# Float32 expert weights on halves of the array's columns, token rows picked on chip, and a new order of loads, gates and fillers in a two-layer encoder

## The chip, the core and the metric

The kernel runs on one core of one Trainium2 chip. The metric is the device time of one execution in microseconds. Before the change three runs took 2182.93, 2183.04 and 2193.12 us; the median is 2183.04 us. The engines are TensorE (PE, matrix products), VectorE (DVE), ScalarE (ACT), GpSimd (POOL) and SyncE (SP, which here only issues transfers).

## What is computed

512 tokens of width 1024 pass two layers. All tensors are float32.

```python
for layer in range(DEPTH):                      # 2
    if layer % 2 == 0:                          # 12 heads of 64 on an 8 x 64 grid, window 8 x 16
        proj = x @ na_w_in; tok = neighbourhood_attention(q, k, v, rpb)
    else:                                       # 4 heads of 192, bidirectional, chunkwise
        proj = x @ ml_w_in; tok = mlstm_mixer(proj, conv, gates, norm)
    mixed = concatenate([tok, memory_attention(q_mem, mem_k, mem_v)])
    x = layer_norm(ALPHA * x + mixed @ w_out[layer])
    # top-1 of 4 groups, then top-2 of its 8 experts:
    # h = silu(xblk @ w1[e]) * (xblk @ w3[e]); y = h @ w2[e]   (1024 -> 512 -> 1024, 32 experts)
    x = layer_norm(ALPHA * x + hierarchical_moe(x, ...))
```

## The kernel before, in words

The kernel is written engine by engine, with semaphores between them; the order on each engine is the order of the code, and no scheduler changes it. Both layers go through the same stages: x is turned (`transposed_x`), the input projection runs over chunks of 256 output columns (10 in the first layer, 13 in the second), then attention (in the second layer only the four memory heads, then `mlstm`), the output projection in four chunks, the first norm, the routing, the experts and the second norm with the sum of each token's two results.

Products of the projections use float16 in two parts: a chunk is loaded as float32 into one of two places in AREA, ScalarE writes the high part (`chunk_high_part`, L1045), VectorE the rest (`chunk_low_part`, L1323), and TensorE sums three products (L609). SyncE loads chunk n once chunk n-2 is converted (`load_chunk`, L914).

The copies of v: the first layer's attention reads v in windows of 32 grid columns. SyncE stores v (`v_rows`, L967), waits for it, and reads it back in eight copies (L973), in its queue between the loads of the sixth and the seventh weight chunk.

The experts. The 512 tokens with two picks each are laid out in blocks of 64 rows; an expert has at least one block. The first layer has 32 blocks here, the second 36. Behind the routing, GpSimd scatters the token numbers to `slot_token` in memory (L1881), reads the table back and gathers each block's rows from `x_rows` (L1899). An expert's weights are three pieces of 2 MB (w1, w3, w2). SyncE loads each into one of three staging places (L925, L928); ScalarE writes the high part (`high_part`, L1076) and VectorE the low part (`low_part`, L1404 to L1412) into one of two sets of places; TensorE multiplies. The rows of a block are its high and its low parts side by side, 128 stationary columns, so that the results lie in the upper and the lower 64 partitions: 32 products of 512 columns for w1 and w3 (L844), 16 transposes of the next block's rows (L825), 8 of h (L856), and 16 products for w2 (L865). ScalarE moves the upper halves, VectorE adds the lower ones. SyncE stores the result (L936) ahead of the loads of the expert three further on. Each engine loops over the experts and, inside, over an expert's blocks, with counts that it reads from `blk_i`.

The first five pieces are converted during the output projection (`EARLY`); `norm1` finishes three tiles on VectorE (L1419, L1421) and one with GpSimd; the result is split once more into two parts (L1220, L1796) for `x_rows`.

The second layer's gates are 16 columns of its seventh chunk. ScalarE and VectorE make log f (L1168, L1170, L1495) after the projection, TensorE turns them to rows after the attention (L725), VectorE scans the rows (L1523, L1529), TensorE turns two of them back (L731). `mlstm` then loops over four heads: the broadcast rows (L745), the scores of head h (L751), and the sums of head h-1 (L765), whose results VectorE normalises (L1551 to L1580). `keep_busy` (L555) issues products whose result nobody reads.

## Time and profile before

| what | value |
|---|---|
| median of three runs | 2183.04 us |
| lowest and highest | 2182.93 and 2193.12 us |
| span of the profiled execution | 2166.3 us |
| median over that span | 16.7 us |
| PE busy | 1572.9 us (73%) |
| DVE busy | 1599.4 us (74%) |
| ACT busy | 1264.6 us (58%) |
| POOL busy | 226.2 us (10%) |
| mean granted TensorE clock | 0.838 |
| transfers | 508.62 MB, mean 235 GB/s |
| expert weight loads | 192 of 2048 KB |
| zeros stored at the start | 8 of 512 KB |

The span of the profiled execution runs from its first to its last instruction; of that execution no other time is given, so the timed runs' median stands beside it with what lies around the span. "Busy" is the time in which an engine works on an instruction; a float32 product counts as two instructions of TensorE in the records. The granted clock is a share of 2.4 GHz and has two levels, 1.2 and 2.4 GHz; 0.838 is a mean over the span. The share of the transfer engines (DMA) is the mean over 16 of them. A name such as RING or AREA is a region of on-chip memory, with `out<-in`; L and a number is a line of the kernel. `x32` is a number of instructions, and what stands in brackets is the idle time of the engine just before, with what ended it.

### The profile page before, as it was taken

To read this page: it belongs to the slowest core of one execution; us is meant where nothing else is said; L and a number is where in the kernel's file an instruction comes from. 1 tells how busy PE (TensorE), PEld (TensorE's weight loads), DVE (VectorE), ACT (ScalarE), POOL (GpSimd) and SP (SyncE) were. 2 spreads that over 40 slices of the span, in tenths; PEclk is the share of its full clock that TensorE was granted. 3 is DMA by queue.
4 is the path that set the end of the run, shared out by engine and by line. 5 is a ranking of instruction groups with operands and counts; after the bars stand their busy time and mean duration, and the time that the engine had idled before them with its cause. 6 is when DMAs were issued, how large, how long until landed. Compare 5 with 4: busy or idle time off the path is not lost.

```text
span 2166.3 us, 27575 instructions
## 1 busy us (share of the span) xinstructions
PE 1572.9 (73%) x8892; PEld 830.5 (38%) x8893; DVE 1599.4 (74%) x1700; ACT 1264.6 (58%) x1402; POOL 226.2 (10%) x242
## 2 busy tenths in 40 slices
PE   6969893777777676774998798827777676777771
PEld 5626671333333333332476346613333333333330
DVE  2327894899999999966933447937999998797945
ACT  2215552778888888863433213426888887786842
POOL 1400012000000001003001000120000000000003
PEclk8989996888888888886998579958888888888885
DMA  9340182799999999954331003527899999797923
GB/s 288 109 136 5 42 329 88 276 358 361 362 358 357 361 355 360 361 185 129 118 101 40 1 0 138 236 93 262 331 357 361 358 359 357 253 361 259 356 104 126
DMA packets 122516, 508.62 MB, mean 235 GB/s; under 512 B 21828, under 2 KB 55136, under 8 KB 106080
## 3 DMA queue, kind: packets, MB, share of 16 engines
q1 hardware_dynamic: 111552, 472.71, 60.5%
q0 software_dynamic: 10912, 35.20, 5.2%
q8 instruction: 34, 0.56, 0.1%
q14 instruction: 18, 0.15, 0.0%
HBM read 477.45 MB, written 30.45 MB: 234 GB/s over the span
## 4 chain that ended last, share of the span: by engine, by line
DVE 33%; PE 23%; issue 18%; ACT 10%; DMA 9%; DVEq 3%; SPq 1%; POOL 1%; ACTq 1%; POOLq 0%
DVE RING L1412 13%; PE PS L609 10%; ACT RING L1076 6%; DMA RING<-in_moe_w 5%; PE PS L844 3%; DVE AREA L1692 2%; PE PS L751 2%; PE PS L865 2%; DMA AREA<-in_na_w_in 2%; DVE AREA L1704 2%; DVE AREA L1708 2%; DVE AREA L1699 2%; ACT AREA L1254 2%; PE PS L856 2%; DVEq L482 1%
## 5 line engine op out<-in xcount | busy, mean ns | idle before, releaser
L1412 DVE SCALAR_TENSOR_TENSOR RING<-RING 128x2048 f16<-128x2048 f32 (+1 forms) x384 | 789.1, 2110 | 59.8 <-ACT RING L1076 59.7
L1076 ACT ACTIVATE RING<-RING 128x2048 f16<-128x2048 f32 (+1 forms) x384 | 649.6, 1758 | 55.4 <-DMA RING<-in_moe_w 49.7
L844 PE MATMUL PS<-RING,AREA 128*128 128x512 f16 x2176 | 485.1, 382 | 2.7 <-ACT AREA L1233 2.7
L865 PE MATMUL PS<-RING,AREA 128*128 128x512 f16 x1088 | 383.8, 530 | 49.9 <-issue 49.9
L844 PEld LDWEIGHTS PS<-RING,AREA 128*128 128x128 f16 x2176 | 213.4, 98 | 263.1 <-issue 9.0
L856 PE MATMUL PS<-const,AREA 64*128 64x64 f16 x544 | 35.7, 220 | 302.5 <-DVE AREA L1708 302.5
L865 PEld LDWEIGHTS PS<-RING,AREA 128*128 128x128 f16 x1088 | 133.4, 127 | 276.8 <-issue 244.3
L609 PE MATMUL PS<-RING,XT 128*128 128x256 f16 (+1 forms) x1728 | 188.0, 272 | 12.9 <-DVE RING L1323 9.8
L609 PEld LDWEIGHTS PS<-RING,XT 128*128 128x128 f16 x1728 | 164.4, 99 | 36.9 <-DVE RING L1323 12.4
L609 PE MATMUL PS<-XT,RING 128*128 128x512 f16 x672 | 147.8, 383 | 23.4 <-DVE RING L1323 20.7
L1895 POOL COPY idx_now<-slot_tab 64x1 int32 (+1 forms) x70 | 38.2, 546 | 1094.6 <-PE PS L825 1086.1
L1323 DVE SCALAR_TENSOR_TENSOR RING<-AREA,RING 128x2048 f16<-128x2048 f32 (+1 forms) x31 | 75.2, 2424 | 96.3 <-ACT RING L1045 94.5
L856 PEld LDWEIGHTS PS<-const,AREA 64*128 64x128 f16 x544 | 27.5, 112 | 308.8 <-issue 308.8
L1699 DVE TENSOR_TENSOR AREA<-PS,AREA 64x512 f32<-64x512 f32 x68 | 46.1, 677 | 129.9 <-ACT AREA L1252 129.7
L1252 ACT ACTIVATE AREA<-PS 64x512 f32<-64x512 f32 x136 | 76.8, 587 | 60.2 <-PE PS L844 60.1
L1260 ACT ACTIVATE AREA<-PS 128x512 f16<-128x512 f16 x68 | 40.6, 597 | 114.2 <-PE PS L856 114.2
L609 PEld LDWEIGHTS PS<-XT,RING 128*128 128x128 f16 x672 | 65.9, 98 | 104.2 <-DVE RING L1323 24.1
L1233 ACT ACTIVATE AREA<-PS 128x1024 f16<-128x1024 f16 x70 | 71.6, 1023 | 54.2 <-PE PS L825 52.6
L1045 ACT ACTIVATE RING<-AREA 128x2048 f16<-128x2048 f32 (+1 forms) x31 | 59.2, 1910 | 73.0 <-DMA AREA<-in_na_w_in 46.8
L1241 ACT ACTIVATE AREA<-PS 64x1024 f32<-64x1024 f32 x70 | 71.4, 1021 | 49.9 <-DMA y_rows<-AREA 27.9
L1692 DVE TENSOR_TENSOR AREA<-PS,AREA 64x1024 f32<-64x1024 f32 x70 | 84.6, 1208 | 16.0 <-ACT AREA L1241 16.0
L825 PE MATMUL PS<-const,AREA 64*128 64x64 f16 x1120 | 45.4, 192 | 59.3 <-DMA AREA<-x_rows,idx_now 59.3
(222 smaller groups left out, 1726.2 us busy)
## 6 DMA issues: line engine op xcount, KB each, us to landing
RING<-in_moe_w SPq DMA_DIRECT2D x192, 2048.0 KB, 9.4
y_rows<-AREA SPq DMA_DIRECT2D x70, 256.0 KB, 9.0
AREA<-in_ml_w_in SPq DMA_DIRECT2D x12, 1024.0 KB, 5.3
AREA<-in_na_w_in SPq DMA_DIRECT2D x10, 1024.0 KB, 13.1
AREA<-in_w_out SPq DMA_DIRECT2D x8, 1024.0 KB, 8.0
y_rows<-RING POOLq DMA_DIRECT2D x8, 512.0 KB, 13.7
x_rows<-RING POOLq DMA_DIRECT2D x2, 2048.0 KB, 7.4
RING<-v_rows SPq DMA_DIRECT2D x8, 384.0 KB
```

The source lines that it names most:

```text
L609: mm = nc.tensor.matmul(out, x[:, a, k, :], w[:, b, k, :], start=(k == 0 and n == 0), stop=(k == KT - 1 and n == 2))
L844: mm = nc.tensor.matmul(PS[:, bank, :], xgT[:, k, :], parts[q][piece][:, a, k * FE:(k + 1) * FE], start=(k == 0 and a == 0), stop=(k == KT ...
L856: mm = nc.tensor.transpose(bank[:, k * P + a * CAP:k * P + (a + 1) * CAP], h_parts[:, a, k * P:(k + 1) * P], ident16[0:CAP, 0:CAP])
L865: mm = nc.tensor.matmul(PS[:, 4 + c, :], hT[:, k, :], parts[q][2][:, a, k * D + c * FE:k * D + (c + 1) * FE], start=(k == 0 and a == 0), s ...
L1076: nc.scalar.activation(parts[q][piece][:, 0, lo:hi], staged[piece][:, lo:hi], ACT.Copy, scale=W_SCALE).then_inc(w_high[l], 1)
L1233: nc.scalar.activation(xgT.rearrange("p k s -> p (k s)"), PS[:, 0, :].bitcast(F16), ACT.Copy)\
L1241: nc.scalar.activation(y_blk.rearrange("p (a b) -> p a b", b=512), PS[CAP:P, 4:6, :], ACT.Copy)\
L1252: nc.scalar.activation(dst, PS[CAP:P, bank, :], ACT.Copy).then_inc(upper[l], 1)
L1323: nc.vector.scalar_tensor_tensor(out=chunk_parts(l, n)[:, 1], in0=chunk_staged(l, n), scalar=W_SCALE, in1=chunk_parts(l, n)[:, 0], op0=ALU ...
L1412: ins = nc.vector.scalar_tensor_tensor(out=low[:, lo:hi], in0=staged[piece][:, lo:hi], scalar=W_SCALE, in1=high[:, lo:hi], op0=ALU.mult, o ...
L1692: nc.vector.tensor_tensor(y_v, PS[0:CAP, 4:6, :], y_v, ALU.add).then_inc(y_ready[l], 1)
L1699: nc.vector.tensor_tensor(hs, PS[0:CAP, 1, :], hs, ALU.add).then_inc(h1_summed[l], 1)
```

## The change

- **Experts in float32.** Weight pieces are multiplied as they are loaded. There are nine places of 2 MB (`piece_slot`; one of them is XT), so three experts; an expert's piece is reloaded when the last block that used it has been multiplied (`reload`). The 64 rows of a block are 64 stationary columns, and each half of the output columns is written to its own 64 partitions of the result bank, so in its own half of the array's columns.
- **Row picks on chip.** XH holds the normalised tokens in two float16 parts. VectorE compares the destinations with 64 places (`select`), TensorE multiplies the resulting 0/1 matrix with XH (`gather_rows`), two blocks ahead; ScalarE copies the rows, TensorE turns them, VectorE applies the norm's gain and shift by partition (`turned_out`). `x_rows`, `slot_token` and their transfers go. ScalarE copies and stores a block's result in three classes of places.
- **First norm.** The norm writes (x - mean) / deviation only, tiles 0 and 2 on ScalarE and 1 and 3 on VectorE; gain and shift follow where XT is drained and, for the residual, in `affine`.
- **Loads.** The first weight chunk is issued before the memory; GpSimd's zeros wait for the early loads; v goes to its windows in 16 copies on chip; the output projection's third chunk is loaded before the attention's end.
- **Gates.** log f, the row transposes, the scans and the column transposes stand inside the second layer's projection; GpSimd's product of `o_gate` waits for the first masked rows of the mLSTM.
- **mLSTM.** The sums of head h-1 stand ahead of the scores of head h.
- **Fillers** at the memory attention's tail, around the rank products; fewer ahead of x1T.

```diff
@@ places of the weights @@
+PIECE = 4096
+SLOTS = 9
+HF = FE // 2
+        def piece_slot(e3, piece):
+            j = (3 * e3 + piece + 6) % SLOTS
+            if j == 5:
+                return j, XT[:].rearrange("p k t -> p (k t)")
+            return j, RING[:, PIECE * j:PIECE * (j + 1)]
@@ attention, TensorE @@
                     if s in (1, 2):
                         keep_busy(2)
+                    if l == 1 and s > len(units[1]):
+                        keep_busy(2, PS[:, 7, :])
@@ experts, TensorE @@
+            def gather_rows(l):
+                for n, (t, a) in enumerate(itertools.product(range(TT), range(2))):
+                    for half in range(2):
+                        mm = nc.tensor.matmul(PS[CAP * half:CAP * half + CAP, 5, :], onehot[l][:, t, :],
+                                              XH[:, t, a, 512 * half:512 * half + 512],
+                                              start=(n == 0), stop=(n == 2 * TT - 1))
+                mm.then_inc(rows_full[l], 1)
+            def turn_rows(l):
+                for k in range(KT // 2):
+                    mm = nc.tensor.transpose(PS[:, 0, k * P:(k + 1) * P], rows[l][:, k * P:(k + 1) * P], ident)
+                mm.then_inc(xgT_full[l], 1)
                     for bank, piece, full in ((1, 0, h1_full), (2, 1, h3_full)):
+                        slot, w = slots[piece]
+                        pe.wait_ge(w_in[slot], landed)
                         for k in range(KT):
-                            for a in range(2):
-                                mm = nc.tensor.matmul(PS[:, bank, :], xgT[:, k, :],
-                                                      parts[q][piece][:, a, k * FE:(k + 1) * FE],
-                                                      start=(k == 0 and a == 0), stop=(k == KT - 1 and a == 1))
+                            for half in range(2):
+                                mm = nc.tensor.matmul(PS[CAP * half:CAP * half + CAP, bank, 0:HF], xgT[l][:, k % 4, k // 4, :],
+                                                      w[:, k * FE + HF * half:k * FE + HF * half + HF],
+                                                      start=(k == 0), stop=(k == KT - 1))
@@ loads, SyncE @@
+            def reload(l, e, e3):
+                last = last_block(e)
+                for piece, used in enumerate((h1_full, h3_full, y_full)):
+                    sp.wait_ge(used[l], last)
+                    load_piece(l, e + 3, e3, piece)
-                        sp.dma_start(v_rows.rearrange("(t p) f -> p t f", p=P), v_nat.rearrange("p t a f -> p t (a f)")).then_inc(v_out, 16)
-                        sp.wait_ge(v_out, 16)
                         for b in range(NBLK):
-                            for j in range(2):
-                                sp.dma_start(v_win[:, 2 * b + j].rearrange("p a f -> p (a f)"),
-                                             rows[4 * j:4 * j + 4, KEY0[b]:KEY0[b] + KC, :]).then_inc(v_in, 16)
+                            for r in range(4):
+                                at = GRID_W * (r % 2) + KEY0[b]
+                                sp.dma_start(v_win[KC * r:KC * r + KC, 2 * b:2 * b + 2].rearrange("p j a f -> p j (a f)"),
+                                             v_nat[at:at + KC, r // 2::2].rearrange("p j a f -> p j (a f)")).then_inc(v_in, 16)
+                for e in range(3):
+                    for piece in range(3):
+                        if l == 1 and (e, piece) == (1, 1):
+                            wait_full(sp, l, ("out", 0, 1))
+                        if (e, piece) == (2, 2):
+                            wait_full(sp, l, ("logitsT", 0))
+                        load_piece(l, e, e, piece)
@@ experts, ScalarE: in place of the conversions @@
+                        act.wait_ge(h1_full[l], g)
+                        nc.scalar.activation(silu_h[l], PS[:, 1, 0:HF], ACT.Silu).then_inc(silu_ready[l], 1)
+                        rows_out(g + 2)
+                        act.wait_ge(y_full[l], g)
+                        nc.scalar.activation(y_blk[l][q], PS[:, 4, :], ACT.Copy).then_inc(y_ready[l], 1)
+                        for h in range(2):
+                            act.dma_start(y_rows[bass.ds(g * CAP, CAP), FE * h:FE * h + FE], y_blk[l][q][CAP * h:CAP * h + CAP, :])
@@ experts, VectorE: in place of the conversions @@
+                with dve.Fori(1, end) as g:
+                    nc.vector.tensor_tensor(h_blk[l], PS[:, 2, 0:HF], silu_h[l], ALU.mult).then_inc(h_ready_e[l], 1)
+                    nc.vector.tensor_copy(hT[l], PS[:, 3, 0:HF]).then_inc(hT_ready[l], 1)
+                    turned_out(g + 1)
+                    select(g + 3)
@@ second layer's projection, VectorE @@
-                    for n in range(8, n_proj[1]):
-                        chunk_low_part(1, n)
+                    chunk_low_part(1, 8)
                     forget_rows()
+                    chunk_low_part(1, 9)
+                    chunk_low_part(1, 10)
+                    gate_sums()
+                    chunk_low_part(1, 11)
+                    gate_maxima()
+                    chunk_low_part(1, 12)
+                    gate_columns()
@@ start, GpSimd @@
+            pool.wait_ge(kv_in, 16)
+            pool.wait_ge(chunk_in[0][1], 16)
```

The order on TensorE in the loop over an expert's blocks, before (RING holds weights, AREA the rows, PS the result banks, const the identity):

```order
L844 MATMUL PS<-RING,AREA 128x512 x32
L825 MATMUL PS<-const,AREA 128x64 x16
L856 MATMUL PS<-const,AREA 128x64 x8
L865 MATMUL PS<-RING,AREA 128x512 x16
L836 REGISTER_ALU
L836 COMPARE_AND_BRANCH
```

and now:

```order
L884 MATMUL PS<-RING,AREA 64x256 x32
L855 MATMUL PS<-RING,AREA 64x512 x16
L895 MATMUL PS<-CF,AREA 128x128 x2
L863 MATMUL PS<-CF,AREA 128x128 x4
L906 MATMUL PS<-RING,AREA 64x512 x8
L873 REGISTER_ALU
L873 COMPARE_AND_BRANCH
```

The products have 64 result rows instead of 128, the row picks (L855) have come in, and h and the rows are turned whole.

The order on SyncE in the first layer's projection, around the copies of v (L973), before:

```order
L963 DMA RING<-rpb_pad 16x12x265 x8
L914 DMA AREA<-in_na_w_in 128x8x256 x3
L967 DMA v_rows<-RING 128x4x1536
L973 DMA RING<-v_rows 128x1x1536 x8
L914 DMA AREA<-in_na_w_in 128x8x256 x4
```

and now:

```order
L1014 DMA RING<-rpb_pad 16x12x265 x8
L962 DMA AREA<-in_na_w_in 128x8x256 x3
L1022 DMA RING<-RING 32x2x1536 x16
L962 DMA AREA<-in_na_w_in 128x8x256 x4
```

The store has gone, and 16 copies of 32 partitions stand where eight copies stood, still ahead of the last four chunks.

The order on TensorE in the mLSTM (broadcast rows, scores with 512 columns, sums with 193), before:

```order
L725 MATMUL PS<-CF,RING 64x128 x8
L731 MATMUL PS<-CF,RING 128x64 x8
L745 MATMUL PS<-RING,CF 128x512 x2
L751 MATMUL PS<-RING 128x512 x8
L745 MATMUL PS<-RING,CF 128x512 x2
L751 MATMUL PS<-RING 128x512 x8
L765 MATMUL PS<-RING 128x193 x20
```

and now:

```order
L774 MATMUL PS<-RING,CF 128x512 x2
L795 MATMUL PS<-RING 128x512 x8
L774 MATMUL PS<-RING,CF 128x512 x2
L787 MATMUL PS<-RING 128x193 x20
L795 MATMUL PS<-RING 128x512 x8
```

The row and column transposes have moved into the projection, and from the second head on the sums stand ahead of the scores.

## Rows read from the trace of the kernel before

**Rows 1.** Busy times by stretch: start:end, length, busy us (instructions) of each engine.

```profile
core 0: us, PE busy (x) PEld busy (x) DVE busy (x) ACT busy (x) POOL busy (x), PEclk, DMA share, GB/s
372.00:980.00 608.00, 440.69 (x2306) 193.43 (x2305) 540.65 (x400) 479.36 (x452) 47.13 (x63) 0.83 0.91 332
1024.00:1162.00 138.00, 137.93 (x1009) 91.63 (x1010) 73.82 (x83) 46.50 (x59) 0.00 (x0) 1.00 0.37 102
1213.00:1337.00 124.00, 109.29 (x295) 54.80 (x296) 60.04 (x192) 28.60 (x74) 0.00 (x0) 0.75 0.02 6
1446.00:2124.00 678.00, 492.06 (x2592) 216.40 (x2592) 555.66 (x420) 500.70 (x486) 54.10 (x71) 0.84 0.83 301
```

**Rows 2.** Timeline of SyncE, second expert stage: start, length, engine, line.

```profile
1557.76 4.58 SPq L925 DMA_DIRECT2D RING<-in_moe_w  x2
1569.79 0.51 SPq L936 DMA_DIRECT2D y_rows<-AREA  x1
1576.82 4.58 SPq L925 DMA_DIRECT2D RING<-in_moe_w  x2
...
1835.49 18.49 SPq L936 DMA_DIRECT2D y_rows<-AREA  x2
1860.35 4.58 SPq L925 DMA_DIRECT2D RING<-in_moe_w  x2
```

**Rows 3.** Timeline of the start and the copies of v; busy times of 92:100.

```profile
31.27 13.08 PE L609 MATMUL PS<-RING,XT 128*128 128x256 f16 x96 [9.77 <-DVE RING L1323]
...
85.98 18.81 SPq L973 DMA_DIRECT2D RING<-v_rows  x8
130.89 4.45 PE L609 MATMUL PS<-XT,RING 128*128 128x512 f16 x10 [20.68 <-DVE RING L1323]
...
92.00:100.00 8.00, 8.00 (x39) 3.63 (x38) 1.93 (x2) 0.60 (x1) 0.00 (x0) 1.00 0.26 103
```

**Rows 4.** Timeline of the first norm and dispatch, first layer.

```profile
318.18 3.24 DVE L1421 SCALAR_TENSOR_TENSOR X<-X,small,AREA 128x1024 f32<-128x1024 f32 x1
...
328.42 5.82 DVE L1796 SCALAR_TENSOR_TENSOR RING<-X,RING 128x1024 f16<-128x1024 f32 x3
...
344.52 2.94 POOL L1881 DMA_INDIRECT slot_token<-ctok,dest  x1 [9.17 <-DVE dest L1686]
...
371.80 9.92 PE L844 MATMUL PS<-RING,AREA 128*128 128x512 f16 x32 [1.47 <-ACT AREA L1233]
```

**Rows 5.** Timeline around the second layer's memory attention.

```profile
1164.25 5.20 DVE L1495 TENSOR_SCALAR RING<-RING 128x32 f32<-128x32 f32 x1 [18.41 <-ACT RING L1168]
...
1174.67 0.47 ACT L1069 ACTIVATE RING<-PS,mneg 128x256 f32<-128x256 f32 x1 [1.86 <-DVE mneg L1335]
...
1204.04 1.92 PE L725 MATMUL PS<-CF,RING 128*64 128x128 f32 x8 [0.98 <-DVE XT L1383]
```

**Rows 6.** Chain of waits in the mLSTM: start, length, what.

```profile
1218.29 16.02 PE PS L751 x16
...
1263.99 8.50 PE PS L751 x16
```

**Rows 7.** Timeline, products and transposes of TensorE at full clock.

```profile
44.19 7.07 PE L592 MATMUL PS<-RING 128*128 128x256 f32 x32
...
324.00 1.09 PE L570 MATMUL PS<-CF,X 128*128 128x128 f32 x8
...
326.72 7.03 PE L797 MATMUL PS<-XT,wr 128*36 128x512 f32 x16
...
381.65 0.52 PEld L825 LDWEIGHTS PS<-const,AREA 64*128 64x128 f16 x16 [0.42 <-issue]
...
392.53 7.07 PE L844 MATMUL PS<-RING,AREA 128*128 128x512 f16 x32
```

**Rows 8.** Last weight issue (timeline), last product (chain), first expert stage.

```profile
932.22 0.39 SPq L928 DMA_DIRECT2D RING<-in_moe_w  x1
...
974.40 5.31 PE PS L865 x16
```

More of the change, by code:

```diff
@@ L148, in job_order @@
     for kind, c, _, _ in chunk_list(layer):
+        if layer == 1 and (kind, c) == ("o", 0):
+            order += [(("rows", 0), "dve"), (("rows", 1), "dve")]
+        if layer == 1 and (kind, c) == ("o", 2):
+            order.append((("cols", 0), "dve"))
         if layer == 1 and kind == "m":
@@ L1279, in _ @@
+                rows_out(2)
+                act.wait_ge(blocks_ready, l + 1)
+                act.wait_ge(class_set, l + 1)
+                with act.Fori(0, NE - 2, 3) as e:
+                    for q in range(3):
+                        expert(e + q, q)
+                for q in range(2):
+                    expert(NE - 2 + q, q)
                 for step, t in NORM2_ACT:
```

611 lines of the change are left out of this document (279 added, 332 removed).

## The prediction, made before the changed kernel ran

> **What bounds the kernel now.** I read the stages first, with their busy times [rows 1]. The two expert stages are 608 and 678 us of the 2166 us span, and in the first one the DMA engines are busy for 91% of the time while TensorE is busy for 73% at a granted clock of 0.83, and VectorE for 89%. The reader should see two limits there that lie close together, and that both give the same period: the transfer issues of SyncE come every 19.06 us per expert [rows 2]. One expert is 6.29 MB of weights, one block stores 0.26 MB of results and picks up 0.26 MB of token rows; 6.82 MB in 19.0 us is 359 GB/s. The second limit is the chain of a block: where an expert has two blocks, SyncE stores both before it loads on, 24.9 us pass from the first store to the next load instead of 7, and the transfers lose some 16 to 18 us. That happens four times in the second layer (experts 2, 19, 25 and 29), which has 36 blocks for 32 experts (the first has 32). So the first layer is held by transfers and the second by transfers plus four blocks.
>
> Outside the experts, four places wait for something other than work. TensorE stands idle for 20.7 us in the first projection, for a weight chunk that was queued behind the copies of v [rows 3]. From the scatter that waits for the tokens' destinations to the first expert product 27.3 us pass, nearly all of them small transfers of GpSimd [rows 4]. Ahead of the second layer's memory attention ScalarE and VectorE make the forget gates, one small operation of which takes 5.2 us beside a GpSimd operation, and behind it a chain of scans fills most of the 14 us between the transposes of the gate rows and the first scores [rows 5, 6]. The mLSTM works at a clock of 0.75 in sequence, scores and then sums [rows 1, 6].
>
> **The change, expert stage.** It removes the conversion of all weights to two float16 parts (VectorE and ScalarE) and multiplies float32 weights directly, with the 64 token rows as stationary operand and each half of the output columns in its own half of the array's columns. The price of float32 is in [rows 7]: 16 products of 256 columns took 7.07 us, so 0.44 us each; of 512 columns, 8 took 7.03 us, 0.88 us each; a float16 product of 512 columns 0.22 us (32 in 7.07 us); a float32 transpose 0.14 us (8 in 1.09 us). A block now has 32 products of 256 columns, 8 of 512 in float32, 16 of 512 in float16 (the row picks) and 6 transposes. One half after the other this is 14.1 + 7.0 + 3.5 + 0.8 = 25.4 us, and with about 1.2 us for the copy of h and the loop, 26.6 us. With both halves at once it is 7.1 + 3.5 + 1.8 + 0.8 + 1.2 = 14.4 us. No row shows two halves of the array at work together, so these are the two bounds of the block, 14.4 and 26.6 us. I take the lower one: the two halves write different output partitions, hold different weights, and the weight load of one product already runs beside another product in every stage (PEld is busy for 193 us beside 441 us of PE) [rows 1], so the engine does keep several instructions in flight.
>
> With 14.4 us the transfers bound the stage. Their period falls with the picked rows gone: 6.55 MB at 359 GB/s is 18.2 us. Three experts (nine pieces) are loaded before the first product, so 29 are still to come: 3.5 us until the first piece's place is free, 29 x 18.2 = 528 us, and 3.5 us for the last expert's second product: 535 us. Before, first product to last product took 371.8 to 979.7 = 608 us; the last transfer was issued at 932.2, so 47 us of it was a tail of conversions and two waiting experts [rows 4, 8]. Gain: 73 us. In the second layer the extra blocks of experts 19 and 25 hide, since the ring is three experts deep and a block is 3.8 us shorter than a load. The one at expert 2 delays the release of its places: the sixth expert's load can start at 3 x 14.4 + 3.5 = 46.7 us instead of 40 us, +7; the one at expert 29 leaves two blocks and a half behind the last load, +7. So 549 us against 677: gain 128 us. Together 201 us.
>
> Costed at nothing: the picks' comparisons, the gain and shift of xgT, and h's copy on VectorE (about 4 us in an 18 us period, nearest row a 1024-column operation of 2 us [rows 4]); ScalarE's three copies and its two store issues. Their cover is the transfers' period; without it the copy of h and the shift would add some 2 us to each block.
>
> **Start and v.** The first weight chunk is issued before the memory, and GpSimd's 4.2 MB of zeros wait until the early loads have landed. The first product started at 31.3 us [rows 3]; X, CF and one chunk are 3.6 MB, 10 us at 359 GB/s, and the split of xT and of the chunk takes about 9 us behind them: 19 us, gain 12. The 16 new copies of v stay on chip and need no v_rows. Before, eight copies of 0.39 MB took SyncE 18.8 us, since only a quarter of the transfer engines worked (share 0.26, 103 GB/s) [rows 3]. Bounds for the new ones: 30 us at that rate, or 9 us at 359 GB/s. At 9 us the 20.7 us stall is gone, at 30 us half of it stays. A quarter of 16 engines is 4, and the old copies' outer dimension was 4 (rows of the grid); it is now 32 (partitions), so I take all 16 engines: gain 20. The Trainium skill, "DMA: Bandwidth & Descriptors", section "Why a DMA increments its semaphore by 16 and not by 1", says that a copy is spread over the largest number of engines up to 16 that divides both slowest dimensions; by that, 4 there and 16 here. The trace's share of 0.26 agrees with it.
>
> **Dispatch, twice.** The first norm is one pass per tile, two tiles on ScalarE and two on VectorE, without gain, shift and GpSimd (one shift took 3.24 us of VectorE beside GpSimd) [rows 4]: last tile turned 9 us sooner. Behind the destinations, 27 us of scatter, table and gather go; in come the low parts inside VectorE's chain (5.8 us for three, of which some 5 now count) [rows 4], the comparison (1.3 us), two picks (3.6 us), copies, transposes and gain (4 us): 14 us. Net 9 + 13 = 22, taken as 23 per layer with the conversions gone from the output projection: 46 us.
>
> **Gates and attention.** Exp, Ln and the rows' scans go into the projection, where VectorE is busy for 74 of 138 us [rows 1]; TensorE's 16 transposes there cost 2 us. GpSimd's multiplication waits until attention is over. Attention's first exponential came at 1174.7, 12.7 us behind the projection's end at 1162 [rows 1]; without the gates some 3.3 us remain (the scores and a table load), 9.5 less. Of the 14.2 us between the row transposes and the first scores only the 3.8 us of the broadcast rows stay: 10.4 less [rows 5, 6]. The fillers add up to 2 us at the tail. Net 18 us. If VectorE were late inside the projection, TensorE would wait with the o chunks behind it; it has 64 us in hand.
>
> **mLSTM.** The first four scores took 16.1 us at half clock and 8.5 us at full clock later [rows 6]; the fillers keep the clock: 7.5. With the sums ahead of the next head's scores, these run beside VectorE's normalising chain of 11 us instead of before it: some 5 us for each of three heads, 14.5. Bounds: 0 to 40 us (all at half clock, or all at full); I take 22.
>
> **Sum**: 201 + 32 + 46 + 18 + 22 = 319 us, from a span of 2166.3 to 1847 us. The timed runs' median stands 16.7 us above the span, so 1864 us.
>
> **Against the change** speaks a rule of the Trainium skill, "TensorEngine Tiling (Array Packing)", section "Tiling Modes": changing the tiling mode drains the engine. A block changes it at the transposes and back. The old block has one such place, from products on 128 rows to transposes on 64, and the trace shows 0.42 us of idle there [rows 7]. Two of these make the block 15.2 us and the sum 2 us longer (two blocks behind the last load); the forecast leaves them out, as the transfers' period covers them.
>
> **The rivals.**
> *Partly overlapped halves.* Float32 weight loads (two for each product) or the waits between the halves take room, and a block costs 17 us. TensorE then bounds both layers: 68 x 17 = 1156 us of experts against 1084, time 1936 us. For it: a float32 weight load is not short, and no row shows the overlap. Against it: the loads hid wherever products followed each other. The Trainium skill, "TensorE: Matmul & The Clock Gate", section "Part 3: Packing small matmuls — row/col tiling", has 2.38 times for three column tiles, 79% of the full gain; at that efficiency an estimate of the block comes near 17 us too.
> *One half after the other, slower.* TensorE executes the halves in order, 26.6 us a block, and becomes the bound: 68 x 26.6 = 1809 us against 1285, +524, less 118 from the other parts: 2589 us. It decides from 20.6 us a block on (68 x 20.6 = 1285 + 118). For it speaks that nothing in the trace excludes it, against it the overlap of loads and products above.
> *The moves don't do what they say.* The copies of v keep a quarter of the engines, the fillers lose as much as the clock gives, the new order of scores gains nothing: 10 + 7.5 + 14.5 us less, and up to 10 more in the dispatch: about 1905 us.
>
> **Chances.** Forecast 0.68, partly overlapped 0.14, moves without effect 0.05, one after the other 0.12, no change 0.01. The forecast's own range is 1815 to 1905 us; with the partial overlap and its wider block costs the range that holds 8 in 10 is 1815 to 2000. A measurement of this kernel can tell 0.5% (11 us) from no change. Faster 0.87, same 0.01, slower 0.12.
>
> **What would show it.** Right: pairs of 256-column float32 products at 0.44 us a pair, blocks of about 14.4 us where no load is awaited, a period of 18.2 us with the transfer engines busy for 98%, and 535 and 549 us of experts; no idle TensorE before the k chunks; the first expert product about 40 us behind the last statistics; clock near 1 in the first mLSTM scores. Wrong: a period above 18.5 us with TensorE always busy, or TensorE idle for a store, a pick or xgT.

## The result and the profile after

The changed kernel takes 1695.52 us (median of four runs, 1689.75 to 1698.69) against 2186.61 us (four runs, 2182.93 to 2193.12): a ratio of 0.777, 95% interval 0.773 to 0.781. It is faster, as forecast, but 169 us below the predicted 1864 us and well outside the range of 1815 to 2000 us. The profiled execution has a span of 1693.5 us. In some executions of the kernel before the granted clock is lower and the time over 1.5% longer; these are left out of the times given for it.

Busy times by stretch (start:end, length, busy us and instructions of each engine, granted clock, share of the transfer engines, GB/s): the first expert stage, what lies between, the second expert stage, and a piece from the middle of each expert stage.

```profile
core 0: us, PE busy (x) PEld busy (x) DVE busy (x) ACT busy (x) POOL busy (x), PEclk, DMA share, GB/s
312.00:775.00 463.00, 425.59 (x3258) 270.17 (x3256) 110.07 (x233) 66.22 (x137) 0.00 (x0) 1.00 1.00 414
775.00:1165.00 390.00, 341.55 (x2090) 216.76 (x2086) 238.15 (x497) 126.20 (x214) 27.86 (x13) 0.95 0.33 111
1166.00:1650.00 484.00, 471.43 (x3664) 307.65 (x3662) 122.53 (x260) 73.21 (x153) 0.00 (x0) 1.00 0.96 398
400.00:750.00 350.00, 316.05 (x2399) 198.16 (x2397) 76.56 (x167) 49.33 (x103) 0.00 (x0) 1.00 1.01 423
1250.00:1550.00 300.00, 289.20 (x2240) 187.43 (x2237) 70.57 (x154) 46.11 (x95) 0.00 (x0) 1.00 1.01 423
```

The answer to [rows 1] is in the last column. The forecast let the weights and the stored results come and go at 359 GB/s; they do at 423. From the first expert product to the end of the last the stages take 464.5 and 486 us (608 and 677 before), where 535 and 549 were predicted: 133 of the 169 us.

One block of TensorE in the first layer, while the places are still full, in the timeline (start, length, engine, line, how many; a float32 product leaves two records, so x64 are 32 products):

```profile
324.80 7.11 PE L884 MATMUL PS<-RING,AREA 128*64 128x256 f32 x64
331.71 1.93 PE L855 MATMUL PS<-RING,AREA 128*64 128x512 f16 x16
333.56 0.44 PE L895 MATMUL PS<-CF,AREA 128*128 128x128 f32 x2
333.84 0.60 PE L863 MATMUL PS<-CF,AREA 128*128 128x128 f32 x4
334.56 3.65 PE L906 MATMUL PS<-RING,AREA 128*64 128x512 f32 x16
```

The next block starts at 338.02, 13.2 us later. The 32 products of 256 columns take 7.11 us where 16 took 7.07 before [rows 7]: the two halves overlap in full. A block is 1.2 us shorter than predicted, as there is nearly no gap in it: the copy of h, for which time was added, is made while the row picks run. SyncE's reloads follow at first at that pace (each L969 row is w1 and w3 together):

```profile
328.69 3.69 SPq L969 DMA_DIRECT2D RING<-in_moe_w  x2
...
341.91 3.69 SPq L969 DMA_DIRECT2D RING<-in_moe_w  x2
```

and later, behind the transfers, every 15.5 us (455 to 740 us). The other predicted places, in the timelines of TensorE and SyncE: the first projection, the copies of v, the first dispatch, the mLSTM.

```profile
21.94 10.65 PE L629 MATMUL PS<-RING,XT 128*128 128x256 f16 x96 [1.07 <-DVE RING L1355]
...
67.21 72.68 PE L629 MATMUL PS<-XT,RING 128*128 128x512 f16 x336
...
280.79 7.03 PE L827 MATMUL PS<-XT,wr 128*36 128x512 f32 x16 [0.23 <-ACT XT L1262]
...
304.67 1.92 PE L855 MATMUL PS<-RING,AREA 128*64 128x512 f16 x16 [1.90 <-DVE AREA L1832]
307.36 1.92 PE L855 MATMUL PS<-RING,AREA 128*64 128x512 f16 x16 [0.78 <-ACT AREA L1282]
...
995.77 8.50 PE L795 MATMUL PS<-RING 128*128 128x512 f32 x16
...
1080.32 43.35 PE L629 MATMUL PS<-RING,XT 128*128 128x256 f16 x384 [0.96 <-DVE XT L1349]
```

```profile
68.80 10.62 SPq L1022 DMA_DIRECT2D RING<-RING  x16
```

```profile
72.00:76.00 4.00, 4.00 (x20) 1.82 (x19) 0.13 (x1) 0.60 (x1) 3.79 (x6) 1.00 1.01 243
```

The last row has the busy times while the new copies of v run: all transfer engines work, as the prediction took it, but at 243 GB/s and not at the 359 of its lower bound.

The first product comes 9.3 us earlier than in [rows 3], and the projection's last 336 records run through without a stall. From the logits' products to the first expert product (311.56) 30.8 us pass, 45.1 before [rows 4, 7]. The first mLSTM scores take 8.5 us instead of 16.0 [rows 6]; from them to the output projection 84.6 us pass.

### The profile page after: what moved, and what is told of

Same layout as the page of the kernel before. It is cut to its first block, busy times and chain, and to the rows that moved or that the text cites. A ratio compares the mean times of both kernels' runs of the same rounds, so it can differ in the third digit from the quotient of the medians.

```text
span 1693.5 us, 29284 instructions
## 1 busy us (share of the span) xinstructions
PE 1522.0 (90%) x10984; PEld 989.1 (58%) x10985; DVE 665.2 (39%) x1362; ACT 382.8 (23%) x731; POOL 79.8 (5%) x78
## 4 chain that ended last, share of the span: by engine, by line
PE 60%; SPq 14%; DVE 11%; DMA 10%; issue 4%; ACT 2%; DVEq 0%; ACTq 0%
PE PS L629 19%; PE PS L884 17%; SPq L969 12%; DMA RING<-in_moe_w 10%; PE PS L906 8%; PE PS L855 5%; PE PS L795 2%; DVE X L1461 1%; PE PS L574 1%; PE PS L863 1%; SPq L972 1%; PE PS L895 1%; PE PS L827 1%; PE PS L787 1%; DVE RING L1376 1%
## 5 line engine op out<-in xcount | busy, mean ns | idle before, releaser
L884 PE MATMUL PS<-RING,AREA 128*64 128x256 f32 x4352 | 488.8, 380 | 44.6 <-DMA RING<-in_moe_w 41.4
L884 PEld LDWEIGHTS PS<-RING,AREA 128*64 128x64 f32 x4352 | 370.5, 137 | 182.0 <-issue 96.3
L1863 DVE TENSOR_TENSOR AREA<-PS,AREA 128x256 f32<-128x256 f32 x68 | 28.9, 425 | 596.5 <-PE PS L884 596.5
L629 PEld LDWEIGHTS PS<-RING,XT 128*128 128x128 f16 x1728 | 162.3, 98 | 25.2 <-DVE XT L1349 1.8
L906 PE MATMUL PS<-RING,AREA 128*64 128x512 f32 x736 | 168.1, 597 | 5.8
L855 PE MATMUL PS<-RING,AREA 128*64 128x512 f16 x1152 | 141.0, 384 | 7.0 <-DVE AREA L1832 5.5
L1282 ACT ACTIVATE AREA<-PS 128x512 f32<-128x512 f32 x72 | 43.1, 598 | 372.3 <-PE PS L863 356.6
L855 PEld LDWEIGHTS PS<-RING,AREA 128*64 128x64 f16 x1152 | 84.0, 111 | 49.0 <-issue 8.6
L906 PEld LDWEIGHTS PS<-RING,AREA 128*64 128x64 f32 x736 | 58.1, 136 | 86.2 <-issue 86.2
L1296 ACT ACTIVATE AREA<-PS 128x512 f32<-128x512 f32 x68 | 40.6, 597 | 222.6 <-PE PS L906 222.6
L906 PE MATMUL PS<-XT,AREA 128*64 128x512 f32 x352 | 80.4, 597 | 2.8
L574 PE MATMUL PS<-CF 128*128 128x512 f32 (+3 forms) x140 | 63.6, 595 | 0.0
L1826 DVE TENSOR_TENSOR AREA<-places,rel 128x512 f16<-128x512 f32 x74 | 50.6, 684 | 0.1
```

What stands on the lines that cost most here:

```text
L574: nc.tensor.matmul(out, ident, CF[:, 0:out.shape[-1]], start=True, stop=True)
L629: mm = nc.tensor.matmul(out, x[:, a, k, :], w[:, b, k, :], start=(k == 0 and n == 0), stop=(k == KT - 1 and n == 2))
L855: mm = nc.tensor.matmul(PS[CAP * half:CAP * half + CAP, 5, :], onehot[l][:, t, :], XH[:, t, a, 512 * half:512 * half + 512], start=(n == 0 ...
L884: mm = nc.tensor.matmul(PS[CAP * half:CAP * half + CAP, bank, 0:HF], xgT[l][:, k % 4, k // 4, :], w[:, k * FE + HF * half:k * FE + HF * ha ...
L906: mm = nc.tensor.matmul(PS[CAP * half:CAP * half + CAP, 4, :], hT[l][:, (k % 2) * P + (k // 2) * CAP:(k % 2) * P + (k // 2) * CAP + CAP], ...
L1282: nc.scalar.activation(rows[l], PS[:, 5, :], ACT.Copy, scale=1 / X_SCALE).then_inc(rows_ready[l], 1)
```

## The experiments

Times stand beside 1695.5 us for the changed kernel. It was run once more, on another chip (`c1_changed_again`).

> The changed kernel once more, on the same chip as the next run, as a base line for it and for the parts undone. If its time is the same from chip to chip: 1690 to 1699 us.

Measured 1695.55 us (1691.45 to 1697.64). The base line holds from chip to chip. The kernel before does not hold as well: it took 2156.6 to 2193.1 us over all comparisons.

### What held the weights at 359 GB/s?

Three theories: a thin queue (A), contention of the float16 conversions with the transfers in SBUF (B), and the rows picked by GpSimd in the software queue (C). Each was put into the changed kernel by itself.

**Two in flight.** In the reload a wait for the piece two ahead of it (`j` counts the rounds of three experts):

```diff
                 for piece, used in enumerate((h1_full, h3_full, y_full)):
+                    back = 3 * e3 + piece - 2
+                    slot, _ = piece_slot(back % 9 // 3, back % 3)
+                    landed = pieces_landed(l, back % 9 // 3) + (j + (back >= 0)) * 16
...
                     sp.wait_ge(used[l], last)
+                    sp.wait_ge(w_in[slot], landed)
                     load_piece(l, e + 3, e3, piece)
```

> SyncE issues a weight piece only when the one two ahead of it has landed, so at most two are under way, as in the kernel before (1.5 on average), where up to seven could be. Nothing else changes. Theory A (359 GB/s before was a thin queue: each change from one piece to the next costs when little is queued): the rate in the expert stages falls from 424 to 360 to 400 GB/s, the period from 15.5 to 16.4 to 18.2 us, the program gains 50 to 180 us. Theory B (contention in SBUF with the float16 conversions) and theory C (GpSimd's picked rows held the transfers up): no change beyond 1%, period 15.5 us, about 1700 us.

Measured 1692.93 us, 423 GB/s in both stages. Two pieces are as good as the up to seven of the changed kernel. **One in flight** (the same with `- 1`):

> SyncE issues a weight piece only when the one ahead of it has landed. With two under way the rate had stayed at 422 GB/s, so a queue of two is enough; the question is what a change from one piece to the next costs when nothing is queued behind, as it happened in the kernel before (transfer engines busy for only 0.77 of the time at the end of a piece). Theory A' (such a bare change costs 1 to 2.5 us): three a period, 19 to 22 us instead of 15.5, the program 2000 to 2120 us. Rival (the next piece starts at once, a bare change costs under 0.3 us): period under 16.5 us, program under 1760 us.

Measured 2138.74 us, above the 2000 to 2120 expected; busy times of a stretch of the first stage:

```profile
400.00:750.00 350.00, 242.69 (x1530) 143.84 (x1527) 48.13 (x105) 32.59 (x65) 0.00 (x0) 0.87 0.74 277
```

A period is 23.6 us, 8.1 more for three pieces: a bare change from one piece to the next costs 2.7 us, somewhat more than the 2.5 at the upper end of what was expected. It shows as a share of 0.74, which the kernel before did not have (0.98).

**Vector load.** In the first layer four extra operations of 1024 columns on VectorE and on ScalarE for each block:

```diff
+                        for t in range(4):
+                            nc.vector.scalar_tensor_tensor(out=spare, in0=X[:, t, :], scalar=X_SCALE, in1=XH[:, t, 0, :],
+                                                           op0=ALU.mult, op1=ALU.subtract).then_inc(spare_set, 1)
...
```

> Added work in the first layer's experts alone: after each block VectorE runs four operations of 1024 columns from float32 and float16 to float16, in the form of the old conversions, and ScalarE four copies of 1024 columns. The second layer is the control. Theory B (contention with the conversions): the rate in the first layer's stage falls below 400 GB/s, the period above 16.4 us. Theories A and C: the rate stays at 420 GB/s or more wherever TensorE is not what is waited for, period 15.6 us; the added operations lengthen it only if VectorE (some 4 + 4 x 2 = 12 us a block) becomes late, which shows as TensorE waiting for it.

```profile
400.00:750.00 350.00, 320.63 (x2433) 203.11 (x2428) 192.19 (x264) 151.07 (x200) 0.00 (x0) 0.99 1.01 423
1250.00:1550.00 300.00, 289.13 (x2237) 186.88 (x2235) 70.56 (x154) 45.98 (x96) 0.00 (x0) 1.00 1.01 423
```

1695.82 us: VectorE works 192 instead of 77 us of 350, ScalarE three times as long, and the rate stays at 423 GB/s. Theory B falls at this load; in the kernel before VectorE was busy for 421 of 450 us, a load that was not tried here.

**Picks added.** In the second layer GpSimd picks 64 rows of 4 KB for each block, as before the change:

```diff
+                        pool.indirect_dma_start(out=AREA[0:CAP, 3712:4736], out_offset=None,
+                                                in_=moe_w2.rearrange("l e f d -> (l e f) d"),
+                                                in_offset=bass.IndirectOffsetOnAxis(
+                                                    ap=idx_now[:].bitcast(U32), axis=0)).then_inc(extra_in, 16)
```

> Added work in the second layer's experts alone: for each block GpSimd picks 64 rows of 4 KB from DRAM with an indirect transfer, as the kernel before did, into a free place that nobody reads. The first layer is the control. Theory C (the picked rows in the software queue held the transfers up, beyond their own bytes): 6.81 MB at 359 to 390 GB/s, period 17.5 to 19 us, the program 60 to 120 us longer. Theories A and B: 6.81 MB at 424 GB/s, 16.1 us, the program 15 to 25 us longer.

```profile
400.00:750.00 350.00, 315.94 (x2399) 198.17 (x2400) 76.17 (x167) 49.32 (x103) 0.00 (x0) 1.00 1.01 423
1250.00:1550.00 300.00, 257.86 (x1961) 162.64 (x1960) 63.72 (x139) 41.54 (x84) 20.93 (x38) 1.00 1.02 390
```

1738.48 us, between the two expectations. The period is 17.6 us: a pick costs 2.1 us, 0.6 for its bytes and 1.5 beyond them, and all that time the transfer engines count as busy. So a pick does slow the transfers, to 390 GB/s, but 390 is not 359. The other half had to be looked for in the kernel before.

**The kernel before, with parts left out.** `b1_before_no_picks` leaves out all picks but the first, `b2_before_light_conversion` converts from the third expert on 256 columns of each run only, `b3_before_both` does both; in each, the products use what stands there, so the results are wrong and only the times are read.

```diff
-                    pool.indirect_dma_start(out=xg, ...
+                    if first:
+                        pool.indirect_dma_start(out=xg, ...
```

```diff
                 for lo, hi in ACT_RUNS[piece]:
+                    hi = hi if isinstance(e, int) else lo + 256
```

> The kernel before, with the picked rows of all blocks but the first left out (every block multiplies the first block's 64 rows). Theory C (a pick costs 1.4 us beyond its bytes, as the added pick did): period 19.06 - 0.6 - 1.4 = 17.1 us, some 66 x 2.0 = 130 us off the program, 2040 us. Theory A' alone (bare changes between pieces, set by the conversions): only the bytes go or not even these, 18.4 to 19 us, 2130 to 2168 us.

> The kernel before, with most of the conversion of the weights to float16 left out from each layer's third expert on (256 columns of each run are converted, the products use what was there). A piece's place is free as soon as it has landed, so three are always under way and VectorE and ScalarE are no longer what anything waits for. Theory A' + C: only the pick's price stays, 6.82 MB in 17.4 us, the value of the kernel with the added pick (392 GB/s). Theory C alone: the period stays at 19 us. If it falls to 16.1 us (424 GB/s) the pick was harmless here and the conversions' pace was everything.

> Both left out: the picked rows (but the first block's) and most of the conversion. Theory A' + C: nothing is left that slows a transfer, 6.55 MB at 422 GB/s, 15.5 us a period, as in the changed kernel, if TensorE's 14 us block allows it. If a third cause exists (the store of 64 partitions by SyncE's queue ahead of the weights), the period stays above 16 us.

Busy times from 400 to 850, first of the kernel before, then b1, b2 and b3:

```profile
400.00:850.00 450.00, 322.51 (x1699) 141.93 (x1696) 421.02 (x311) 369.99 (x344) 36.23 (x48) 0.84 0.98 359
```

```profile
400.00:850.00 450.00, 324.05 (x1710) 143.11 (x1708) 422.01 (x310) 369.14 (x345) 13.98 (x24) 0.84 0.89 344
```

```profile
400.00:850.00 450.00, 339.11 (x1900) 152.17 (x1900) 205.68 (x345) 201.99 (x386) 36.99 (x54) 0.90 1.01 399
```

```profile
400.00:850.00 450.00, 340.01 (x1886) 152.08 (x1887) 205.95 (x347) 200.81 (x384) 4.62 (x26) 0.90 0.95 383
```

b1 took 2190.44 us (2169.31 before on that chip): without the picks the share falls from 0.98 to 0.89 and the period stays, 19.0 us from one w2 issue to the next. So transfers did not set it; theory C, as a cause of the period, falls. b2 took 2059.81 us with 17.07 us a period, b3 2085.70 with 17.07 as well, at a share of 0.95. (b3's second layer has 37 blocks instead of 36, since the wrong results are routed otherwise; its second expert stage is 20 us longer than b2's, the first is the same.) With the conversion lightened the period falls by 1.9 us, and then too the picks change nothing: a third limit stands there, at 17.07 us, which is not the transfers either (TensorE's chain of a block is the nearest candidate; it was not tried). What set the old period is in the waits of VectorE in the kernel before, from 400 to 850 (who waited, for whom, us, times, longest):

```profile
DVE RING L1412 <- ACT RING L1076: 23.9, 48, 0.6
DVE AREA L1704 <- ACT AREA L1254: 4.0, 24, 0.2
```

421.0 us busy, 23.9 and 4.0 us waiting for ScalarE's part of the same conversions and of h: 448.9 of 450 us. From 1560 to 1830, in the second layer, it is 253.0, 14.2 and 2.4 of 270. VectorE, with its waits for ScalarE, was the bound in the steady part of both expert stages, and it waited for no transfer. ScalarE did, for 12.8 of the 450 us; in b1 that wait is gone, and VectorE's waits (23.7 and 4.0 us) and the period stay.

Why was the share full all the same? The queues of the same stretch, of the kernel before (the picks are in the software queue) and of b1: packets, MB, share.

```profile
q1 hardware_dynamic: 21360, 155.20, 93.3%
q0 software_dynamic: 1920, 6.29, 5.1%
```

```profile
q1 hardware_dynamic: 20908, 154.99, 88.9%
```

The picks' own packets are 5.1%, and beside them the same weights and stores take 93.3 instead of 88.9%: it is the 4 KB packets that take longer (183 against 161 ns on average, by the records of the single packets). The 16 KB packets take 694 ns with the picks and 692 without, against 615 in the changed kernel; with one piece in flight they take 700 there. So a part of the full share is stretched packets that the picks don't explain. That goes with few pieces in flight, but no run of the kernel before varied their number alone. (b1's 21 us more lie outside the expert stages, whose lengths stay: 10 us ahead of the first, 13 between the two. What makes them was not followed up; it is a single run, and the kernel before varies by more.)

### Is it now the transfers?

**w2 in pairs of rows.** The same bytes in packets of 8 KB instead of 4 KB; TensorE turns every second column of h:

```diff
-        w2_v = moe_w2.rearrange("l e (k p) f -> (l e) p k f", p=P)
+        w2_v = moe_w2.rearrange("l e (h p c) f -> (l e) p h (c f)", h=2, c=2)
...
-                        mm = nc.tensor.transpose(PS[:, 3, c * P:(c + 1) * P], h_blk[l][:, c * P:(c + 1) * P], ident)
+                        mm = nc.tensor.transpose(PS[:, 3, c * P:(c + 1) * P], h_blk[l][:, c::2], ident)
```

> The changed kernel, but w2 is loaded with two neighbouring rows on a partition, in packets of 8 KB instead of 4 KB, and TensorE turns h by every second column to match; the bytes, the number of instructions and the products stay. In the changed kernel a packet of 4 KB takes 159 ns (25.8 B/ns), one of 16 KB 611 ns (26.8 B/ns). If transfers alone bound the experts: 8 KB lie between, 26.3 to 26.6 B/ns, w2's third of the bytes goes 2 to 3% faster, a period falls by 0.1 to 0.16 us, the program by 6 to 10 us, to 1686 to 1690 us. If something else holds the period (as VectorE did in the kernel before): no change beyond 2 us.

> w2 in packets of 8 KB, once more, beside the changed kernel on the same chip. If the transfers' packets bound the expert stage, as the rate of 427 instead of 423 GB/s says: 65 experts' loads by 0.14 us, 6 to 10 us less than the changed kernel. If the 8 us between the two batches were the chip's: within 3 us of it.

Measured 1687.52 us (1686.06 to 1689.21), and on the chip of the base line 1688.70 (1683.28 to 1691.41) against 1695.55: 6.9 us less, 427 instead of 423 GB/s in both stages. Busy times of the second one, from the first stage:

```profile
400.00:750.00 350.00, 321.39 (x2442) 203.07 (x2438) 76.26 (x167) 48.97 (x103) 0.00 (x0) 1.00 1.01 427
```

Beside the order of h's columns only the packets changed, and the time followed: between the profiled executions of that chip the two stages are 4.5 and 3.7 us shorter. The gain is 0.4%; on that chip the two ranges just miss each other, and the changed kernel's first four runs (from 1689.75 us) reach into that of this version.

So the transfers set the pace now where they are waited for, but TensorE is close behind. Its waits for weights, in the first stage (312 to 776) and in the second (1166 to 1652):

```profile
PE PS L884 <- DMA RING<-in_moe_w: 33.4, 36, 1.4
```

```profile
PE PS L884 <- DMA RING<-in_moe_w: 8.0, 9, 1.3
```

In the first layer 32 blocks of 13.2 us are 423 of 464.5 us, in the second 36 are 476 of 486. Faster transfers alone could take some 10 us more from the second layer, by this estimate.

### How do the halves overlap?

**Halves in turn.** All k of one half, then all of the other, in w1, w3, the picks and w2:

```diff
-                        for k in range(KT):
-                            for half in range(2):
+                        for half in range(2):
+                            for k in range(KT):
```

> Every product of the changed kernel stays; only the order changes: all products of the left half of the output columns, then all of the right half, in w1 and w3, the row picks and w2. Theory 1 (two halves run together because their instructions alternate, and one alone fills half the array): neighbours in the stream now write the same partitions, so nothing overlaps; 32 products of 256 columns take 14 us instead of 6.9, a block 24 to 26.6 us instead of 13.2, and the program about 68 x (25.5 - 15.6) = 670 us more: 2300 to 2450 us. Rival (the speed comes from the 64-column weights being light, not from the halves running together): the block stays at 13 to 14 us and the time within 10 us of the changed kernel's 1695.

Measured 1961.64 us, a block of 17.8 us: neither expectation. **Halves mirrored**, so that only four changes of half are left in a block: w1 left, right; w3 right, left; picks left, right; w2 right, left:

> As e1, all products of one half and then all of the other, but in an order in which neighbours are always of the same half: w1 left, right; w3 right, left; picks left, right; w2 right, left. Theory 1 (a product runs beside the next one in the stream if that is of the other half, and e1 was quick because w1's right half ran beside w3's left, and so on): now nothing is left to run beside anything, a block takes the full 14.1 + 7.0 + 3.5 us and some 1 to 2 us of turns and waits, 25 to 26.6 us, the program 2320 to 2420 us. Rival (a product of 64 rows by itself costs less than 0.44 us for 256 columns): 17 to 20 us a block as in e1, 1960 to 2080 us.

Measured 2184.74 us (2178.01 before). The timeline of a block:

```profile
504.68 12.36 PE L884 MATMUL PS<-RING,AREA 128*64 128x256 f32 x64
516.88 2.78 PE L855 MATMUL PS<-RING,AREA 128*64 128x512 f16 x16
519.59 0.44 PE L895 MATMUL PS<-CF,AREA 128*128 128x128 f32 x2
519.87 0.60 PE L863 MATMUL PS<-CF,AREA 128*128 128x128 f32 x4
520.59 5.39 PE L906 MATMUL PS<-RING,AREA 128*64 128x512 f32 x16
```

A block is 21.1 us, again neither. The single records explain both: within one half those of 256 float32 columns start every 216 ns, two to a product, so a product of 64 rows costs the 0.43 us that one of 128 rows cost; at a change of half four records start within 57 ns of a neighbour, so TensorE begins four passes of the other half early and no more. That hides 4 x 0.216 = 0.9 us a change, and 1.7 us in w2, whose passes of 512 float32 columns take 0.43 us each. With seven changes (halves in turn) instead of four the block is 3.3 us shorter, 1.1 each; with none it would be some 25 us, by this estimate. Interleaved by k, every record has a neighbour (starts 36 and 180 ns apart in turn), and the gain is the full factor of two. The Trainium skill, "TensorE: Matmul & The Clock Gate", section "Part 3: Packing small matmuls — row/col tiling", has 2.38 times for three tiles, 79% of three; here two gave 2.0, the full gain.

### The other parts, undone one by one

> Undone in the changed kernel: in the mLSTM the scores of head h stand ahead of the sums of head h-1 again, as before. By the prediction's term the new order is worth some 5 us for each of three heads, 14.5 us: 1705 to 1712 us. Rival (VectorE's chain over the decay and the products with the scores is what each head waits for, whatever TensorE's order): under 4 us.

```diff
                 for h in range(ML_HEADS + 1):
+                    if h < ML_HEADS:  # scores of head h
+                        ...
                     if h >= 1:        # sums of head h - 1
                         ...
-                    if h < ML_HEADS:
-                        ...
```

Measured 1712.43 us (1706.86 to 1719.71), +16.9. From the first scores to the output projection 101.8 us instead of 84.6. One row shows a part of it: the second group of scores runs at half clock.

```profile
1024.95 15.67 PE L781 MATMUL PS<-RING 128*128 128x512 f32 x16 [1.30 <-DVE RING L1606]
```

> Taken out of the changed kernel: the filler products at the memory attention's tail and the two groups of five around the rank products. By the prediction's term the first four mLSTM scores go back to half clock, 16 instead of 8.4 us for each 8 products (+7.5 us), and the row picks and first products of the experts may start at half clock (up to +3 us a layer): 1700 to 1710 us. Rival (the mLSTM's chain is bound by VectorE, which hides slow scores): within 3 us of the changed kernel.

```diff
-                    if l == 1 and s > len(units[1]):
-                        keep_busy(2, PS[:, 7, :])
...
-                keep_busy(5, bank_of(l, ("x1T", 5)))
```

Measured, with both groups of five gone, 1703.23 us (1703.06 to 1704.31), +7.7. The first scores:

```profile
993.32 16.10 PE L793 MATMUL PS<-RING 128*128 128x512 f32 x16
```

> Undone in the changed kernel: v goes to its windows through DRAM again, one store and eight copies of 0.39 MB in which a quarter of the transfer engines works, ahead of the last four chunks. By the prediction TensorE idles for some 20 us in the first projection again: 1712 to 1718 us. Rival (the earlier start leaves more slack, so the copies hide in part): 5 to 15 us.

```diff
+                        sp.dma_start(v_rows.rearrange("(t p) f -> p t f", p=P), v_nat.rearrange("p t a f -> p t (a f)")).then_inc(v_out, 16)
+                        sp.wait_ge(v_out, 16)
                         for b in range(NBLK):
-                            for r in range(4):
+                            for j in range(2):
...
```

Measured, with the eight copies of the kernel before, 1715.50 us (1713.64 to 1719.17), +20.0, and the stall is back:

```profile
117.92 43.38 PE L631 MATMUL PS<-XT,RING 128*128 128x512 f16 x192 [19.86 <-DVE RING L1359]
```

> Undone in the changed kernel: the memory is issued ahead of the first weight chunk, and GpSimd's 4.2 MB of zeros go out at once. By the prediction the first projection product comes 12 us later, at 31 to 34 us instead of 21.9: 1705 to 1710 us. Rival (the lost time is made up inside the projection, whose chunks then wait less): under 5 us.

```diff
-            load_chunk(0, 0)
             sp.dma_start(mem_in, ...
+            load_chunk(0, 0)
-            pool.wait_ge(kv_in, 16)
-            pool.wait_ge(chunk_in[0][1], 16)
```

Measured 1706.73 us (1705.29 to 1708.30), +11.2:

```profile
32.21 12.01 PE L629 MATMUL PS<-RING,XT 128*128 128x256 f16 x96 [9.47 <-DVE RING L1355]
```

## Why the prediction was wrong

**The experts' price (201 us predicted, 334 measured).** The failing step is the first one, "6.82 MB in 19.0 us is 359 GB/s", together with "with 14.4 us the transfers bound the stage". 359 GB/s was a demand: VectorE let one expert through in 19 us, and the bytes of an expert divided by that give 359 whatever the transfers can do. The share of 0.98 seemed to confirm it. But a stretched packet counts as busy too: the picks and their effect on the 4 KB packets made up what the share lost in b1 (0.98 to 0.89), and the period stood still. In the changed kernel the period is 15.5 us, not 18.2. The trace of before held two warnings. VectorE's busy time and waits fill 448.9 of 450 us, in a view that the prediction did not use; its own row had VectorE at 89% [rows 1], a mean over the whole stage with the start and the tail in it. And in a stretch without picks, this row of the kernel before, the output projection of the first layer:

```profile
264.00:311.00 47.00, 47.00 (x391) 39.86 (x392) 41.33 (x42) 23.70 (x14) 0.00 (x0) 0.95 1.00 398
```

shows 398 GB/s. With 423 GB/s the prediction's own formula gives 3.5 + 29 x 15.5 + 3.5 = 456 and 470 us, against the 464.5 and 486 measured; in the second layer TensorE's 36 blocks alone, 476 us, are more than that. The Trainium skill, "DMA: Bandwidth & Descriptors", section "Where 436 GB/s comes from", has 435 GB/s for the fabric, about 358 for a core's part of the memory, and says that the latter binds between HBM and SBUF. My wrong reading lay so close to the 358 that it looked explained; the runs here, on one core, go past it, at 423 to 427.

**The block (14.4 us).** 13.2 us. The lower bound was the right one to take. The mode change, which the prediction left out, cannot cost more than the 1.0 us by which the block exceeds its products, and most of that are its six transposes.

**One half after the other (2589 us, chance 0.12).** Its price is about right (some 25 us extrapolated for 26.6 priced), and its turning point is roughly borne out: 20.6 us a block was to decide, and with 21.1 us the mirrored kernel takes 2185 us, in a single run, against 2178. But neither order of whole halves reaches 26.6, as each change hides 0.9 to 1.7 us. That the halves ran at once in the changed kernel hung on their order k by k. The prediction's ground for the lower bound was that weight loads run beside products; in the mirrored kernel they do so as well (196 us of loads beside 348 us of products from 400 to 750). So the ground did not decide, and the choice of the bound was in part luck. **Partly overlapped halves** (17 us) did not occur.

**Start and v (12 + 20 us).** 11.2 and 20.0 by undoing. The 16 issues take 10.6 us of SyncE, near the lower bound of 9; moving the 3.1 MB takes some 14 us at about 230 GB/s, by an estimate from the stretch above, and no load waits long enough to hold up TensorE. The first layer's expert products begin 60.2 us earlier than before, from the start, v, and the dispatch together.

**Dispatch (23 us a layer).** From the output projection's end to the first expert product 63.6 us before, 39.2 now: 24.4. Second layer, with the output projection: 110.4 and 85.2, 25.2. Right.

**Gates and attention (18 us).** Projection's end to first scores 56.2 us before, 35.7 now, and the projection 3.3 us longer: 17.2. Right.

**mLSTM (22 us, bounds 0 to 40).** 117.6 us before, 84.6 now: 33, a term mis-sized by 11. The two parts undone give 16.9 and 7.7; the rest was not taken apart. The likely missing piece is the clock: it was 0.75 in [rows 1], 0.87 over the mLSTM with either part undone, and is 1.00 now. The 14.5 us of the order were priced as overlap alone, but undoing it also puts a later head's scores at half clock (15.67 us for 8.50). How much of the 11 us this makes rests on these rows, not on a run of its own.

**From the span to the median (+16.7 us).** The changed kernel's median is 2 us above its profiled span. The 16.7 us were the difference between two executions of the kernel before, which spreads over 37 us, and nothing that an edited kernel inherits: the profiled one itself took 2168.1 us. That term is 15 of the 169 us.

**The moves don't do what they say (0.05).** Excluded for the copies of v, the fillers and the order of the scores, each by its own run.

## What to carry to other kernels

Before a rate is used as a ceiling, show that it is one: add up the busy time and the waits of the busiest engine in a steady stretch and see for what it waits, and look for a higher rate anywhere else in the same trace. A full share of the transfer engines is no proof; a change that takes transfers away and leaves the period alone is a proof of the contrary. Of the three orders tried here, two column halves were worth their factor of two only where their instructions alternate one by one.

## What the hardware showed that I had not expected

- A single core moves 423 GB/s, weights in packets of 4 and 16 KB and its stores together, 427 with 8 in place of 4 KB, for hundreds of microseconds; two transfers of 2 MB in flight suffice, with one each change costs 2.7 us.
- An indirect pick of 64 rows of 4 KB costs 2.1 us of the weights' time for its 0.26 MB, 1.5 us of it beyond its bytes, and the share hardly shows it (1.02 for 1.01).
- TensorE begins four passes of the other column half while one half works, and waits for the rest.
